# Three output projections in seven half-size products each, with the sums, copies and order that go with them

### What does this kernel compute?

```python
h   = rms_norm(x, attn_norm)
proj = h @ w_in                                   # (256, 1024) @ (1024, 6560)
gates = sigmoid(proj[..., OFF_GATE:] + b_gate)    # three gates of 256 x 1024
y_a = (b_g * conv3(c_g * h_c)) @ w_out_conv       # (256, 512) @ (512, 1024)
y_b = latent_attention(...)    @ w_out_mla        # (256, 512) @ (512, 1024), softmax inside
y_c = stick_breaking(...)      @ w_out_sb         # (256, 512) @ (512, 1024)
merged = gates[0] * y_a + gates[1] * y_b + gates[2] * y_c
x = x + merged @ w_o                              # (256, 1024) @ (1024, 1024)
x = x + experts(rms_norm(x, ffn_norm))            # 4 groups of 8, best two of one group
# after both layers: rms_norm(x, final_norm)
```

### Which lines change?

All three branch outputs are made as seven products of 128x512 by 256 deep, in Winograd's form of Strassen's scheme, with four sums of weight quarters (128x1024 each) and four of activation quarters (128x256 each) on GpSimd. Three of the seven products are accumulated onto a bank that holds an earlier one, two of them onto the first product's bank after VectorE has read it. ScalarE copies four of them out of their banks, and VectorE forms each output quarter by one addition from a copy and the common bank. Where GpSimd summed 128x2048 in one instruction it now uses four of 128x512. In the softmax VectorE no longer subtracts the maximum nor adds up the exponentials: ScalarE takes the negated maximum as bias and accumulates the sum, head by head (16 instructions in place of 2). VectorE's normalization moves behind the first quarter of the stick-breaking branch. The last branch's quarters are transposed one at a time, and the projection takes its blocks in the order 0, 2, 1, 3, ..., and waits for each transposed quarter by itself. The packing of the latent key weights now comes ahead of that of the query weights.

```diff
+SPLIT = (0, 2, 1)
+Y_ORDER = (0, 1, 2, 3, 4, 6, 5)
...
+WO_ORDER = (0, 2, 1, 3, 4, 5, 6, 7)
+
+
+def turned_in(i):
+
+    return ((), (), (0,), (2,), (1, 3), (4,), (5,), (6,))[i]
...
+    for k in Y_ORDER:
+        by = "dve" if k in (0, 3, 5) else "act"
+        if k in (3, 5, 4):
+            p.place(("y", l, b, k), by, p.jobs[("y", l, b, {3: 0, 5: 0, 4: 2}[k])][1])
+        elif banks:
+            p.place(("y", l, b, k), by, banks[k])
+        else:
+            p.add(("y", l, b, k), by)
+        if b == BRANCHES[2] and k == 6:
+            p.place(("mT", l, 0), "act", 5)
...
+        branch_jobs(p, l, 1, {0: 3, 1: 4, 2: 6, 6: 7})
+        p.place(("mT", l, 1), "act", 4)
+        for i, n in enumerate(WO_ORDER):
+            if i == 1:
+                p.place(("mT", l, 2), "act", 5)
+            for m in turned_in(i):
                 p.place(("tr2", l, m), "dve", 2)
-            p.place(("wo", l, n), "dve", n % 2)
-            if n == 0:
-                p.place(("mT", l, 3), "act", 5)
-        p.place(("route", l, 0), "dve", 3)
+            p.place(("wo", l, n), "dve", i % 2)
+            if i == 1:
+                p.place(("mT", l, 3), "act", 4)
...
+            def branch_sums(l, b):
+
+                n = 4 * split_at[(l, b)]
+                b11, b12, b21, b22 = y_weights(l, b)
+                t2, at = y_t2(b), y_sums(b)
+
+                def weight_sum(i, dst, x, y):
+
+                    for c in range(2):
+                        last = nc.gpsimd.tensor_tensor(dst[:, c, :], x[:, c, :], y[:, c, :], ALU.subtract)
+                    last.then_inc(y_weight_sums, 1)
+                    pool.wait_ge(y_weight_sums, n + i)
+
+                def act_sum(i, dst, x, y, op):
+
+                    nc.gpsimd.tensor_tensor(at[:, dst], x, y, op).then_inc(y_act_sums, 1)
+                    pool.wait_ge(y_act_sums, n + i)
+
+                for k in range(2):
+                    wait_unit(pool, "wy", l, 2 * b + k)
+                if b == 0:
+                    pool.wait_ge(conv_ready, l + 1)
+                    wait_pe(pool, "z", l, 5)
+                elif b == 2:
+                    wait_pe(pool, "pvs", l, 1)
+                else:
+                    wait_pe(pool, "pT", l, 5)
+                weight_sum(1, b12, b12, b11)
+                weight_sum(2, t2, b22, b12)
+                if b == 2:
+                    wait_read(pool, "pvs", l, 1)
+                elif b == 1:
+                    wait_read(pool, "pvm", l, 1)
+                    wait_pe(pool, "y", l, 2, 5)
+                a11, a12, a21, a22 = y_quarters({0: yc, 2: osT, 1: omT}[b])
+                act_sum(1, 0, a21, a22, ALU.add)
+                act_sum(2, 1, at[:, 0], a11, ALU.subtract)
+                act_sum(3, 2, a11, a21, ALU.subtract)
+                act_sum(4, 3, a12, at[:, 1], ALU.subtract)
+                wait_pe(pool, "y", l, b, 0)
+                weight_sum(3, b11, t2, b11)
+                wait_pe(pool, "y", l, b, 1)
+                weight_sum(4, b21, t2, b21)
...
-                    nc.gpsimd.tensor_tensor(dst, x, y, ALU.subtract).then_inc(weight_sums, 1)
+                    for c in range(HC):
+                        cols = slice(512 * c, 512 * (c + 1))
+                        last = nc.gpsimd.tensor_tensor(dst[:, cols], x[:, cols], y[:, cols], ALU.subtract)
+                    last.then_inc(weight_sums, 1)
...
+                        if b in SPLIT:
+                            wait_pe(pool, "y", l, b, 3)
...
+            def branch_product(l, b, k, src):
+
+                n = 4 * split_at[(l, b)]
+                ps = begin("y", l, b, k)
+                a11, a12, a21, a22 = y_quarters(src)
+                b11, b12, b21, b22 = y_weights(l, b)
+                at, t2 = y_sums(b), y_t2(b)
+                left = (a11, a12, at[:, 0], at[:, 1], at[:, 3], at[:, 2], a22)[k]
+                right = (b11, b21, b12, t2, b22, b11, b21)[k]
+                if k in (0, 1):
+                    wait_unit(pe, "wy", l, 2 * b + k)
+                elif k == 2:
+                    pe.wait_ge(y_act_sums, n + 4)
+                    pe.wait_ge(y_weight_sums, n + 1)
+                elif k != 4:
+                    pe.wait_ge(y_weight_sums, n + {3: 2, 5: 3, 6: 4}[k])
+                onto = k in (3, 4, 5)
+                for c in range(2):
+                    mm = pe.matmul(ps[:, :], left[:, c, :], right[:, c, :], start=c == 0 and not onto, stop=c == 1,
+                                   skip_group_check=True)
                 mm.then_inc(pe_done, 1)
...
-                for j in range(3):
-                    branch(l, 1, j, omT)
-                for j in range(2):
-                    turn_merged(l, j)
-                branch(l, 1, 3, omT)
-                turn_merged(l, 2)
-                wait_unit(pe, "wo", l, 0)
-                for j in range(2):
-                    wait_read(pe, "mT", l, j)
-                wo_block(l, 0, range(DC))
-                turn_merged(l, 3)
-                wait_read(pe, "mT", l, 2)
-                wo_block(l, 1, range(HC, DC), HC, HC - 1)
-                wait_read(pe, "mT", l, 3)
-                wo_block(l, 1, range(HC), HC, HC - 1)
-                pe.wait_ge(wr_ready, l + 1)
-                for n in range(TT, 2 * WO_BLOCKS):
-                    if n % TT == 0:
+                for k in Y_ORDER[:6]:
+                    branch_product(l, 1, k, omT)
+                turn_merged(l, 0)
+                branch_product(l, 1, Y_ORDER[6], omT)
+                turn_merged(l, 1)
+                for i, n in enumerate(WO_ORDER):
+                    if i < 2 or i > 3 and i % 2 == 0:
                         wait_unit(pe, "wo", l, n // TT)
-                    wo_block(l, n, range(HC))
-                    for m in turned_in(n):
+                    first, second = (range(HC), range(HC, DC)) if n != 1 else (range(HC, DC), range(HC))
+                    if i in (0, 2):
+                        wait_read(pe, "mT", l, i)
+                    wo_block(l, n, first, first[0], second[-1])
+                    for m in turned_in(i):
                         turn_block(l, m)
-                    wo_block(l, n, range(HC, DC))
-                    for m in turned_in(n):
+                    if i == 1:
+                        turn_merged(l, 2)
+                    if i in (0, 2):
+                        wait_read(pe, "mT", l, i + 1)
+                    wo_block(l, n, second, first[0], second[-1])
+                    if i == 1:
+                        turn_merged(l, 3)
+                        pe.wait_ge(wr_ready, l + 1)
...
+            def branch_copies(l, b):
+
+                if b not in SPLIT:
+                    return
+                w, c, f = y_rows(b)
+                n = 4 * split_at[(l, b)]
+                for k, dst, scale in ((1, w, 1.0), (2, c, 1.0), (4, w, 1.0), (6, f, -1.0)):
+                    wait_pe(act, "y", l, b, k)
+                    if k == 4:
+                        act.wait_ge(y_used, n + 1)
+                    done(act.activation(dst, B("y", l, b, k)[:, :], ACT.Copy, scale=scale), "y", l, b, k)
...
-                act.wait_ge(ssub_ready, l + 1)
-                act.activation(z1[:, :, :], z1[:, :, :], ACT.Exp)
-                act.activation(z0[:, :, :], z0[:, :, :], ACT.Exp).then_inc(exp_ready, 1)
+                act.wait_ge(max_ready, l + 1)
+                for k, z in enumerate((z1, z0)):
+                    for h in range(H):
+                        last = act.activation(z[:, h, :], z[:, h, :], ACT.Exp, bias=less_max[:, h, k:k + 1],
+                                              accum_out=exp_sum[:, h, k:k + 1])
+                last.then_inc(exp_ready, 1)
...
+            def merge(l, b, j, g, y):
+
+                t, n = QUARTERS[j]
+                m = merged[:, t, n * 512:(n + 1) * 512]
+                if b == BRANCHES[0]:
+                    return dve.tensor_tensor(m, g, y, ALU.mult)
+                link(dve.tensor_tensor(g, g, y, ALU.mult))
+                return dve.tensor_tensor(m, m, g, ALU.add)
+
+            def gated_sums(l, b, between):
+
+                w, c, f = y_rows(b)
+                for j, (k, copied, dst) in enumerate(((0, 1, w), (3, 4, w), (5, 2, c), (None, 6, f))):
+                    g = work_rows(l)[(0, 1, 3, 2)[j]]
+                    if k is not None:
+                        wait_pe(dve, "y", l, b, k)
+                    wait_read(dve, "y", l, b, copied)
+                    ins = dve.tensor_tensor(dst, dst, B("y", l, b, 0)[:, :], ALU.add)
+                    if j == 2:
+                        link(ins)
+                    else:
+                        done(ins, "y", l, b, (0, 3, None, 5)[j])
+                        so_far()
+                    dve.wait_ge(sig_ready, 4 * branch_at[(l, b)] + j + 1)
+                    ins = merge(l, b, j, g, dst)
+                    if b == BRANCHES[2]:
+                        ins.then_inc(added, 1)
+                        dve.sem_inc(y_used, 1)
+                    else:
```

(150 more changed lines are left out.)

7 lines of the change are left out of this document (3 added, 4 removed).

### What does the profiler show before the change?

The page is one execution under the profiler, slowest core; times in us unless marked ns, Lnnn a source line. Parts: engine busy times, 40 slices in busy tenths (PEclk is TensorE's granted clock), DMA queues, the critical chain, the costliest instruction groups (busy, mean ns, idle before and its releaser), DMA issues.

```text
span 997.7 us, 13774 instructions
## 1 busy us (share of the span) xinstructions
PE 927.1 (93%) x5744; PEld 565.2 (57%) x5744; DVE 343.0 (34%) x678; ACT 208.7 (21%) x450; POOL 138.3 (14%) x80
## 2 busy tenths in 40 slices
PE   8999999999998998997899999999999989977875
PEld 5788646454774544553558885464548744444443
DVE  2424623853244121311140427239432342211013
ACT  3141132142231110111120501221322311111112
POOL 0230252530000000000010304443300000000000
PEclk9999999999999997998999999999999999989889
DMA  8963254567758999999999332545667599999996
GB/s 280 339 236 137 85 168 169 168 227 280 295 212 363 421 423 422 424 421 423 363 292 391 117 137 84 170 168 169 254 251 295 223 422 422 424 421 424 422 418 220
DMA packets 88847, 288.87 MB, mean 290 GB/s; under 512 B 17617, under 2 KB 31953, under 8 KB 65873
## 3 DMA queue, kind: packets, MB, share of 16 engines
q1 hardware_dynamic: 88784, 287.97, 75.0%
HBM read 286.90 MB, written 1.05 MB: 289 GB/s over the span
## 4 chain that ended last, share of the span: by engine, by line
PE 77%; DMA 14%; DVE 4%; SPq 3%; issue 1%; ACT 1%; DVEq 0%; ACTq 0%
PE bank L936 15%; PE bank L860 14%; PE bank L947 8%; DMA ring<-in_w_exp_down 7%; PE bank L970 6%; DMA area<-in_w_exp_down 6%; PE bank L895 6%; PE bank L876 5%; PE bank L987 4%; PE bank L998 4%; PE bank L1293 4%; SPq L744 3%; DVE area L2039 1%; PE bank L1198 1%; PE bank L1268 1%
## 5 line engine op out<-in xcount | busy, mean ns | idle before, releaser
L794 POOL TENSOR_TENSOR ring<-ring 128x2048 f32<-128x2048 f32 x24 | 110.5, 4606 | 267.1 <-PE bank L936 194.5
L860 PE MATMUL bank<-hT,ring 128*128 128x256 f32 x640 | 139.0, 379 | 0.0
L860 PEld LDWEIGHTS bank<-hT,ring 128*128 128x128 f32 x640 | 121.4, 190 | 17.2 <-issue 0.6
L970 PE MATMUL bank<-ring,area 128*32 128x256 f32 x1376 | 115.5, 388 | 9.9 <-DMA ring<-in_w_exp_up 9.6
L947 PE MATMUL bank<-ring,area 128*128 128x512 f32 x192 | 83.8, 593 | 0.3 <-ACT hT L1512 0.3
L936 PE MATMUL bank<-ring 128*128 128x512 f32 x192 | 83.8, 594 | 0.0
L970 PEld LDWEIGHTS bank<-ring,area 128*32 128x32 f32 x1376 | 56.5, 111 | 38.7 <-issue 14.5
L987 PE MATMUL bank<-ring,area 128*32 128x512 f32 (+1 forms) x356 | 60.6, 624 | 18.2 <-DMA area<-in_w_exp_down 7.7
L826 POOL TENSOR_TENSOR rope_t<-area 128x128 f32<-128x128 f32 x32 | 12.3, 405 | 443.4 <-PE bank L1306 299.6
L998 PE MATMUL bank<-area 128*128 128x512 f32 (+1 forms) x136 | 64.8, 616 | 5.7 <-DVE area L2050 5.7
L970 PE MATMUL bank<-area 128*32 128x256 f32 x512 | 68.1, 384 | 0.1
(11 more groups left out here) (314 smaller groups left out, 1038.7 us busy)
## 6 DMA issues: line engine op xcount, KB each, us to landing
ring<-in_w_in SPq DMA_DIRECT2D x47, 1024.0 KB, 7.7
ring<-in_w_exp_up SPq DMA_DIRECT2D x44, 1024.0 KB, 18.7
ring<-in_w_exp_gate SPq DMA_DIRECT2D x38, 1024.0 KB, 22.5
ring<-in_w_exp_down SPq DMA_DIRECT2D x35, 1024.0 KB, 21.6
area<-in_w_exp_gate SPq DMA_DIRECT2D x23, 1024.0 KB, 11.9
area<-in_w_exp_down SPq DMA_DIRECT2D x18, 1024.0 KB, 24.6
ring<-in_w_o SPq DMA_DIRECT2D x8, 1024.0 KB, 5.1
area<-in_w_exp_up SPq DMA_DIRECT2D x7, 1024.0 KB, 22.6
```

The costliest lines, as they stand in the source:

```text
L794: nc.gpsimd.tensor_tensor(dst, x, y, ALU.subtract).then_inc(weight_sums, 1)
L860: mm = pe.matmul(ps[:, b * T:(b + 1) * T], w[c // HC][:, c % HC, c0:c0 + P], hT[:, c, :], start=c == 0, stop=c == DC - 1)
L970: mm = pe.matmul(ps[mine, 0:FE], xe[:, c, mine], in_unit(name, l, QE * pr + e)[:, c, :], start=c == 0, stop=c == DC - 1, skip_group_check= ...
```

### How fast was the old version?

| | us |
|---|---|
| median of 3 runs | 1000.31 (999.48 to 1000.46) |
| the profiled execution, its own time | 999.45 |
| its span in the profile | 997.7 |
| TensorE matmul busy | 927.1 (93% of the span) |
| VectorE busy | 343.0 (34%) |
| ScalarE busy | 208.7 (21%) |
| GpSimd busy | 138.3 (14%) |
| mean granted clock of TensorE | 0.973 of full speed |

### What happened to the run time?

Run time went up by 0.58%.

The changed kernel took 1005.38 us in the median of ten runs (1004.35 to 1010.38), against 1000.5 us (999.13 to 1002.81) for the kernel before in as many: a ratio of 1.0058, 95% interval 1.0041 to 1.0074. It is slower by about half a per cent. The profiled execution took 1010.05 us, so it stands at the upper end of the ten, and what its trace adds up to is more than the median's difference.

The account below looks back on a forecast made before the run. The prediction took TensorE to set the pace where the change acts: 1000.3 - 10.3 (fewer products) + 4.2 (waits, about 2.1 us a layer) - 0.5 (projection) = 993.7 us, with a range of 989.5 to 997.5.

Parts of the forecast that it names:

- TensorE's saving: Six branches: seven products take 12.01 us instead of 13.73, so 1.72 us less each, 10.3 us in all.
- Waits between products: Branches: 0.3 us idle before the fourth product, and the same before the last product in two of three branches.
- The normalization between two sums: Stick-breaking branch: normalization (1.22 and 2.28 us) between two VectorE sums makes the last product wait some 0.8 us more.
- They fit: GpSimd's new sums, about 12 us a branch, fit since it is idle for 27 us before its middle batch.
- the strongest way to the other side: GpSimd late or holding up VectorE: each branch waits 2.5 us more, about 1008 us; slower kernel given 0.04.
- The reordered projection: Projection's new block order saves little, up to 0.5 us a layer, as its chain had hardly any idle time.
- DMA and the experts: Experts end on DMA at share 1.00; their saturated stretch begins earlier by TensorE's saving, and both layers keep it.

### Why was the prediction wrong?

**TensorE's saving: right.** The step said that seven products of two chunks take 12.01 us where four blocks took 13.73. The convolution branch fell from 13.73 to 12.11 us, the latent branch by 1.7 us. With the stick-breaking branch alone put back to plain blocks the kernel took 994.2 us, under the kernel before by 6.1 us (medians) or 7.3 us (ratio); four branches at 1.65 us are 6.6.

**Waits between products: too many small ones, and the large one missed.** The prediction had 0.3 us before the fourth product and before the last; with 0.8 us more in the stick-breaking branch these are 2.3 us a layer, which it added up to 2.1. In the convolution and latent branches there is no such wait, and in the changed kernel none before the fourth product in any branch. The prediction counted 1.8 us from the second product's end to the end of VectorE's sum, and 0.2 more for signals. By the chain in the stick-breaking branch they are 198.88 to 200.29 = 1.41 us, and the third product covers 1.72. Its 0.27 and 0.23 us "to start" were idle times of ScalarE and VectorE in other places; here the two started 0.02 and 0.10 us behind what released them.

**The normalization between two sums: the step that failed.** The prediction took it at its undisturbed 1.22 and 2.28 us and forecast 0.8 us of waiting in the stick-breaking branch. In each layer TensorE waits 3.7 us before the branch's seventh and last product, which goes onto the first product's bank, and 2.6 to 2.9 us before the transposes of the softmax. The second wait was no term of the forecast. In the first layer its time with those transposes went from 16.4 to 24.1 us, where 14.6 us of TensorE's work are left at full clock. The other 9.5 us are 6.4 us of waits, 2.9 us of slower work and a small rest, and three things made them:

- VectorE is held up by GpSimd. The normalization took 1.88 and 3.35 us, the first quarter's merges 1.37 and 1.64 us instead of 0.69, later ones up to 1.63. In the 3.7 us before the seventh product the normalization's excess is 1.7 us and that of the two merges 1.6; the remaining 0.4 us (an estimate by these differences) would have fitted the forecast. When GpSimd's sums for the next gate were only made to wait until the softmax was turned, all those that no longer met them fell to 1.23, 2.28 and 0.69 us, the two waits to 2.0 and 1.26 us, and the kernel from some 1005 to 1009 us to 1000.1.
- TensorE comes back slow. After 3.73 us of waiting its granted clock was 0.59, after 2.63 us more 0.50 (1.2 GHz). The seventh product took 3.23 us for 1.72, the last transposes 1.97 us for 1.09, and the ones between 2.41 us for 1.93: some 2.9 us in the first layer that no forecast of waits contained. The Trainium skill's page "TensorE: Matmul & The Clock Gate", Part 1, gives the same two levels and calls the lower one what idleness leads to; this trace agrees, with 1.00 before the wait and 0.59 after it. It does not come each time: in one execution with the normalization ahead of the first quarter the clock stayed at 1.00 behind a wait of 3.36 us.
- A part of the waiting is the structure's own. With GpSimd's gate sums out of the way and the normalization ahead of the first quarter, 1.24 us before the fourth product and 1.26 us before the transposes remain, and the branch takes 18.1 us, 1.8 more than plain. Of the 1.24 us some 1.1 are again GpSimd's, now by its sums for the branch itself (the larger normalizing instruction took 3.35 us instead of 2.28). The 1.26 us come with every instruction of VectorE that follows the seventh product at its full speed: the first product's bank serves four sums in turn, and is wanted by the transposes.

**"They fit": GpSimd's sums.** The prediction weighed GpSimd's own time (idle for 27 us ahead of one batch), and it did fit, though the new sums took some 14 us a branch and not 12: in the branches TensorE hardly ever waits for GpSimd, at most 0.4 us at a time even in the variants. But a second price of GpSimd's work is paid by VectorE. The new sums also pushed others into the branch: the first two for the next gate ended at 189.6 us before, ahead of the branch's blocks, and ran from 202.9 to 217.9 us after. The trace before already showed it: the softmax's subtraction of 128x2048, both inputs in SBUF, took 6.59 us at 185.17, while the multiplication of the same size took 2.28 us; a GpSimd sum ran from 185.03 to 189.62:

```profile
185.03 4.59 POOL L794 TENSOR_TENSOR ring<-ring 128x2048 f32<-128x2048 f32 x1 [2.37 <-PE bank L936]
```

```profile
185.17 6.59 DVE L1915 TENSOR_TENSOR area<-area,rope_t 128x2048 f32<-128x2048 f32 x1
```

The prediction named this hold-up as the strongest way to the other side, at 2.5 us a branch in all branches, and gave a slower kernel a chance of 4 in 100. TensorE paid for it in one branch of three, at three times that price.

**The sums by 512 columns.** The prediction gave them no weight. Put back to 2048 columns, with the rest of the change in place, the kernel took 1029.9 us, 24 us more: one normalizing instruction then took 5.13 and the other 6.58 us, the wait before the seventh product grew to 10.2 us, and the convolution branch too lasted 19.75 us instead of 12.11. The Trainium skill's page "SBUF — State Buffer", section "Who interferes with whom", states this as a rule: a VectorE instruction with two SBUF inputs and a GpSimd instruction that reads SBUF exclude each other for the whole of the one that came first. The traces agree (5.13 = 1.22 + 3.9 behind a sum of 4.6 us).

**The reordered projection: right.** The forecast had 0.5 us in all. Latent branch and projection together went from 50.7 to 49.1 us in the first layer and from 51.3 to 49.1 in the second. Without the 1.7 us of the branch that is nothing and some 0.5 us.

**DMA and the experts: right.** They took 213.4 us in the first layer before and 213.8 after (209.3 and 209.7 in the second), so losses and gains of the earlier stages pass through whole.

The sum of the profiled pair: first layer, mixers and projection 173.8 to 178.7 us, which is -1.6 for the convolution branch, +7.7 for the stick-breaking branch, +0.5 for the gate products behind it at the slower clock, and -1.7 for the latent branch: +4.9. The second layer's went from 174.4 to 177.4 (+3.0), the experts add 0.8, and 1.9 us lie before the changed stretch; together 10.6 us. The 1.9 us come and go: the other variants, whose start is the same, began that stretch at 115.1 to some 119 us. The medians differ by 4.9 us. What separates the changed kernel's runs of 1004.4 from those of 1010 us is open. That the clock falls in some runs and not in others would fit, since a variant whose waits were up to 3.4 us ran at 1.00 in its shortest execution and took 3 to 7 us more in the others. Over those six executions the mean granted clock goes from 0.975 in the shortest to 0.964 in the longest. Over the changed kernel's ten it only goes from 0.971 to 0.975 in the short ones to 0.970 in the longest, and there is no trace of a short one, so this is not shown.

The main cause, then: in the stick-breaking branch alone, VectorE's chain of quarters and normalization, stretched by GpSimd's sums, made TensorE wait some 6.4 us a layer and come back at a lower clock, for up to 3 us more. In the traces that costs 7.7 us in the first layer and 6.9 in the second against the plain branch, and eats the 3.3 us a layer that the other two branches gain. Taking the seven products out of this one branch, with their sums on GpSimd and the normalization between them, turned 1005 us into 994 us, and only delaying GpSimd's sums for the next gate turned it into 1000 us.

### What carries over to other kernels?

When work goes to GpSimd, list VectorE's instructions with both inputs in SBUF that run beside it, and price each at up to one whole GpSimd instruction more (here 3.9 and 4.3 us beside sums of 4.6); a row that is longer than its size explains, like the 6.59 us here, is the sign. Where they must overlap, short instructions (here sums of 512 columns instead of 2048) and a later start of sums that nobody needs yet are cheap cures: they gave 24 us and 5 to 9 us here. Fewer matmuls with a reader between them are worth it only where the reading engine has its slack at that very point, and a wait of 2 to 4 us on TensorE can bring the slower clock behind it, as it did here after 2.0 and 3.73 us and once did not after 3.36.

### What did the runs show of the hardware?

- VectorE and GpSimd took turns by whole instructions: two GpSimd sums of 4.6 us took 10.27 us, and VectorE's 128x1024 and 128x2048 instructions among them 5.13 and 6.58 us instead of 1.22 and 2.28. VectorE instructions with one input in PSUM kept 0.69 us throughout.
- TensorE's granted clock was 0.53 after a wait of 2.0 us in one kernel, 0.59 after 3.73 us in another, and 1.00 after waits of 1.24 and 1.26 us; after 3.36 us it was once still 1.00.
- ScalarE's exponentials by head, with bias and accumulated sum, followed each other every 0.39 us for 128 columns and every 0.49 us for 256, so 16 of them 7.0 us instead of 2.9 us for two. That cost nothing here: with the stick-breaking branch plain and this part kept, the chain never touched ScalarE in that stretch.
